# Second attention: shared sums of softplus chunks, added by VectorE ahead of the products over later keys

**Profile.** One profiled execution on the slowest core, in us unless ns is written; L12 is line 12 of the kernel. 1 busy time (PEld: TensorE's weight loads), 2 busy tenths in 40 slices (PEclk: granted clock), 3 DMA queues, 4 the chain that ended last, 5 costly groups with the idle time before them and its releaser, 6 DMA issues. The chain is left out here.

```text
span 3384.2 us, 53427 instructions
## 1 busy us (share of the span) xinstructions
PE 3265.9 (97%) x22016; PEld 2682.5 (79%) x22016; DVE 1648.6 (49%) x2662; ACT 1335.0 (39%) x2035; POOL 966.2 (29%) x610
## 2 busy tenths in 40 slices
PE   7999999999999999999999989899999999899998
PEld 6776888888778678888887868888887768888887
DVE  5887335212259853430303674544544566454453
ACT  5656323323355642332325362343324353343322
POOL 4335002444343520134443341231101342141100
PEclk9999999999999999999999999999999999999999
DMA  4201222222221023222232100212222200212221
GB/s 159 79 22 51 96 93 95 102 91 100 93 94 63 2 93 105 92 97 97 93 127 90 63 1 4 101 50 99 99 99 95 86 1 4 77 51 99 99 93 70
DMA packets 63899, 264.28 MB, mean 78 GB/s; under 512 B 17472, under 2 KB 32192, under 8 KB 35008
## 3 DMA queue, kind: packets, MB, share of 16 engines
q1 hardware_dynamic: 63680, 261.12, 22.2%
HBM read 259.01 MB, written 2.10 MB: 77 GB/s over the span
## 5 line engine op out<-in xcount | busy, mean ns | idle before, releaser
L1602 POOL TENSOR_TENSOR w_lo_f<-raw_f,w_hi_f 128x2048 fp32r<-128x2048 f32 x60 | 276.1, 4602 | 400.9 <-ACT w_hi_f L401 400.9
L413 PE MATMUL ps<-u_hi,w_hi_d 128*128 128x512 f32 (+1 forms) x768 | 290.6, 378 | 8.0 <-POOL u_lo L3084 6.2
L415 PE MATMUL ps<-u_hi,w_lo_d 128*128 128x512 f32 (+1 forms) x768 | 286.9, 374 | 0.0
L414 PE MATMUL ps<-u_lo,w_hi_d 128*128 128x512 f32 (+1 forms) x768 | 286.8, 373 | 0.0
L401 ACT ACTIVATE w_hi_f<-raw_f 128x2048 fp32r<-128x2048 f32 x64 | 122.0, 1909 | 256.6 <-PE ps L415 244.0
L413 PE MATMUL ps<-hid_hi,w_hi_f 128*128 128x512 f32 x512 | 199.2, 389 | 0.0
L414 PE MATMUL ps<-hid_lo,w_hi_f 128*128 128x512 f32 x512 | 199.2, 389 | 0.0
L415 PE MATMUL ps<-hid_hi,w_lo_f 128*128 128x512 f32 x512 | 199.2, 389 | 0.0
L728 POOL TENSOR_TENSOR w_lo_a<-raw_a,w_hi_a 128x2048 fp32r<-128x2048 f32 x28 | 128.9, 4607 | 194.2 <-ACT w_hi_a L711 194.2
L413 PEld LDWEIGHTS ps<-u_hi,w_hi_d 128*128 128x128 f32 x768 | 146.2, 190 | 36.3 <-POOL u_lo L3084 8.1
L413 PE MATMUL ps<-u_hi,w_hi_f 128*128 128x512 f32 x448 | 174.7, 390 | 0.2
(11 more groups left out here) (488 smaller groups left out, 8462.1 us busy)
## 6 DMA issues: line engine op xcount, KB each, us to landing
raw_d<-in_w SPq DMA_DIRECT2D x70, 1024.0 KB, 4.8
raw_f<-in_w SPq DMA_DIRECT2D x64, 1024.0 KB, 4.8
raw_c<-in_w SPq DMA_DIRECT2D x40, 1088.0 KB, 5.0
raw_a<-in_w SPq DMA_DIRECT2D x22, 1024.0 KB, 4.9
raw_p<-in_w SPq DMA_DIRECT2D x22, 1024.0 KB, 4.8
raw_a<-in_w SPq DMA_DIRECT2D x18, 512.0 KB, 4.9
wo_raw<-in_w SPq DMA_DIRECT2D x4, 1024.0 KB, 5.9
h<-in_x SPq DMA_DIRECT2D x8, 256.0 KB, 5.1
```

Source lines behind the costliest of these rows:

```text
L413: nc.tensor.matmul(out, w_hi, x_hi, start=start, stop=False)
L414: nc.tensor.matmul(out, w_hi, x_lo, start=False, stop=False)
L415: return nc.tensor.matmul(out, w_lo, x_hi, start=False, stop=stop)
L1602: nc.gpsimd.tensor_tensor(WF[2][:, k % 2, :], WF[0][:, k % 2, :], WF[1][:, k % 2, :].bitcast(F32), ALU.subtract).then_inc(S["w_lo"], 1)
```

**Starting point.**

- time, median of 3 runs: 3383.4 us (3379.58 to 3385.26)
- span of the profiled execution: 3384.2 us
- TensorE (PE) busy: 3265.9 us, 97%
- VectorE (DVE) busy: 1648.6 us, 49%
- ScalarE (ACT) busy: 1335.0 us, 39%
- GpSimd (POOL) busy: 966.2 us, 29%

**Computes.**

```python
def stick_breaking_attention(q, k, v):
    ...
        z = jnp.einsum('bhqd,bhkd->bhqk', qb, k).astype(jnp.float32) * scale
        past = kpos[None, :] < qpos[:, None]
        log_keep = jnp.where(past, jax.nn.log_sigmoid(-z), 0.0)
        log_later = lax.cumsum(log_keep, axis=3, reverse=True) - log_keep
        w = jnp.where(past, jnp.exp(jax.nn.log_sigmoid(z) + log_later), 0.0)
        return jnp.einsum('bhqk,bhkd->bhqd', w.astype(v.dtype), v)
```

**Patch.** VectorE gets a step `U` per head that adds masked softplus chunks which several sums share: s2 = chunk (key block 2, query block 3) + chunk (3, 3); s0 = chunk (1, 2) + chunk (2, 2); s1 = chunk (1, 3) + s2. `T` then multiplies ones by these sums: 7 + 5 + 3 + 1 = 16 blocks of 128 columns a head in 9 matmuls, where there were 20 in 10. TensorE waits for all three sums of the head at the start of `T`. `U0 U1` stand behind `G2` in the list, `U2 U3` behind `E7`.

```diff
-                "K0 A0 Z0 P0 P1 A1 P2 L0 V0 V1 L1 S0 G0 G1 S1 P3 E0 E1 K1 G2 R0 R1 T0 T1",
+                "K0 A0 Z0 P0 P1 A1 P2 L0 V0 V1 L1 S0 G0 G1 S1 P3 E0 E1 K1 G2 U0 U1 R0 R1 T0 T1",
                 "E2 W0 X0 X1 C0 G3 W1 Y0 E3 G4 R2 O0 Z1 E4 R3 X2 A2 G5 A3 G6 R4 C1 L2 X3",
-                "S2 S3 R5 L3 G7 Y1 E5 R6 X4 Y2 Y3 R7 E6 C2 E7 T2 B0 T3 X5 W2 X6 W3 C3 Y4 Y5",
+                "S2 S3 R5 L3 G7 Y1 E5 R6 X4 Y2 Y3 R7 E6 C2 E7 U2 U3 T2 B0 T3 X5 W2 X6 W3 C3 Y4 Y5",
...
+            chunk_sums = [place(f"chunk_sums{i}", 25544 + 3 * P * i, 3, P) for i in range(2)]
+
+            def later_blocks(a, c):
+                x, sums = sp[a % 2], chunk_sums[a % 2]
+                own = [(c, TB - c, C2_TRI, x[:, zcols(c)])]
+                if c == 0:
+                    return own + [(1, 1, C1_ONE, x[:, ZO[1]:ZO[1] + P]), (2, 2, C1_ONE, sums[:, 0:2, :].rearrange("p a b -> p (a b)"))]
+                if c == 1:
+                    return own + [(2, 1, C1_ONE, x[:, ZO[2]:ZO[2] + P]), (3, 1, C1_ONE, sums[:, 2, :])]
+                if c == 2:
+                    return own + [(3, 1, C1_ONE, x[:, zcols(3)])]
+                return own
...
                         if what == "T":
                             pe.wait_ge(S["sb_masked"], a + 1)
-                            x = sp[a % 2]
+                            pe.wait_ge(S["sb_sums"], 3 * (a + 1))
                             for g, cs in ZGROUPS.items():
                                 b = bank_to_fill(pe, jobs, ("later", a, g))
                                 for c in cs:
-                                    for c2 in range(c, TB):
-                                        at = ZBANK[c] + (c2 - c) * P
-                                        i = nc.tensor.matmul(ps[:, b, at:ZBANK[c] + L - c * P],
-                                                             cst[:, C2_TRI:C2_TRI + P] if c2 == c else ones, x[:, zcols(c2)],
-                                                             start=(c2 == cs[0]), stop=(c2 == TB - 1), skip_group_check=True)
+                                    blocks = later_blocks(a, c)
+                                    for q, n, w, x in blocks:
+                                        at = ZBANK[c] + (q - c) * P
+                                        i = nc.tensor.matmul(ps[:, b, at:at + n * P], cst[:, w:w + P], x, start=(c == cs[0] and q == c),
+                                                             stop=(q == blocks[-1][0]), skip_group_check=True)
                                 i.then_inc(full[b], 1)
...
+                        if what == "U":
+                            x, (s0, s1, s2) = sp[a % 2], (chunk_sums[a % 2][:, i, :] for i in range(3))
+                            dve.wait_ge(S["sb_masked"], a + 1)
+                            nc.vector.tensor_tensor(s2, x[:, ZO[2] + P:ZO[2] + 2 * P], x[:, zcols(3)], ALU.add).then_inc(S["sb_sums"], 1)
+                            nc.vector.tensor_tensor(s0, x[:, ZO[1] + P:ZO[1] + 2 * P], x[:, ZO[2]:ZO[2] + P], ALU.add)\
+                              .then_inc(S["sb_sums"], 1)
+                            dve.wait_ge(S["sb_sums"], 3 * a + 1)
+                            nc.vector.tensor_tensor(s1, x[:, ZO[1] + 2 * P:ZO[1] + 3 * P], s2, ALU.add).then_inc(S["sb_sums"], 1)
```

More of the change, by code:

```diff
@@ L160, in build @@
         EVEN = ("row_min", "exped", "den_ready", "scaled", "scaled_dve", "first_hi", "hidden_kept", "slab_used", "relu_kept", "hid_sq", "q_kept",
-                "q_ready", "k_ready", "sb_exp", "sb_abs", "sb_soft", "sb_masked", "sb_arg", "sb_weight", "centered",
+                "q_ready", "k_ready", "sb_exp", "sb_abs", "sb_soft", "sb_masked", "sb_arg", "sb_weight", "sb_sums", "centered",
                 "shifted", "gelu", "added", "w_sum", "w_mean", "scanned", "first_exp")
```

**Outcome.** Change in run time: +0.41%.

The changed kernel takes 3395.94 us, median of 7 runs (3391.94 to 3398.8), beside 3383.4 us (3379.58 to 3387.53) for the kernel before: ratio 1.0041, 95% interval 1.0030 to 1.0052. It is slower by some 12.5 us. The prediction was 3399 us, 3391 to 3406.

What follows compares the result with a forecast made beforehand. The prediction took TensorE to bound the kernel. Late starts less saved blocks, plus the clock, gave losses of 4.6 + 4.0 us a layer, 17 us in two, less about 1 us of slack: 3399 us, range 3391 to 3406.

Steps and rivals of the forecast that it cites:

- Saved blocks: Products over later keys: four blocks fewer a head save 0.89 us of TensorE, 1.8 us a pair, 7.2 us over four pairs.
- Late start: TensorE waits for VectorE's sums: products start some 4.4 us late in the first pair, 4.8 us in the second.
- The additions themselves: On VectorE, an addition of 128x128 should take about 0.31 us; the first pair's three come at about 1969.8.
- The clock in the first pair: First pair's products on TensorE, behind an idle of 5 us: the clock adds about 2 us.
- The clock in the second pair: Second pair's products on TensorE: the clock adds 1 us more.
- Slack: Little of the delay comes back on the chain between the pairs: about 1 us off 17 us in two layers.
- The way to the other side: Were the sums there before the masked chunks let TensorE start, 7.2 us gained, 3376 us; faster by over 0.2%: 0.05.

**Why the prediction was right, and where its terms were off.**

The main cause of the 12.5 us is that TensorE starts the products late. They wait for sums which VectorE, in its own order of steps, reaches late: in the traces the first pair started 4.34 us and the second 4.89 us later in each layer, 18.5 us in all, against 7.0 us that the shorter products save. Behind the longer idle time the half clock cost 7.6 us, where it cost 4.4 us before: 3.2 us more, and 14.7 us in all in the attention stage. With the wait kept and the old 20 blocks a head multiplied the kernel took 3406.3 us (ratio to the kernel before on the same chip 1.0070); with the additions kept and the wait gone, 3382.7 us (1.0006); with the change as it is but the clock held by products that were thrown away, 3387.4 us (1.0021). With the additions moved ahead in VectorE's order it took 3386.2 us (1.0012) in one order and 3393.7 us (1.0038) in another, of which more below.

- **Saved blocks: right.** Forecast 0.89 us a head, 1.8 us a pair. With the granted clock at 1.00, a pair took 7.04 us with 32 blocks and 8.78 us with 40: 1.75 us.
- **Late start: right.** Forecast 4.4 and 4.8 us from the end of the VectorE step ahead of the sums and 0.31 us an addition; measured 4.34 and 4.89. VectorE took the additions in their place in line: the first at 1966.98, right behind the reduction that ran to 1967.05, though GpSimd had masked their inputs by 1966.00. The Trainium skill, page "TensorE: Matmul & The Clock Gate", section "Architectural detail: the array is 16× 32×32, not 1× 128×128", says that VectorE's queue is strictly first in, first out; this trace agrees.
- **The additions themselves: right to count them only as delay of the sums.** Made but not awaited, they cost nothing measurable (1.0006, interval 0.9996 to 1.0015).
- **The clock in the first pair: right.** Forecast about 2 us; the pair took 9.40 and 9.06 us, 2.4 and 2.0 over 7.04, in the first layer at a granted clock of 0.50 (1.2 GHz) through its first 4.69 us, behind an idle of 5.19 us. Before, behind an idle of 0.86 us, the clock was 1.00 (2.4 GHz). The Trainium skill, page "TensorE: Matmul & The Clock Gate", section "Part 1: The HAM clock gate (the "warmup" mystery)", has these two levels, with the low one as the idle state that activity releases; the trace agrees.
- **The clock in the second pair: this term was mis-sized.** The prediction added 1 us a layer to what the half clock had cost there before. It cost 1.7 and 1.6 us in the changed kernel and 1.4 and 3.0 us in the kernel before: 0.6 us less a layer, not 1 us more. Behind the longer idle the products did begin at half clock, but they are shorter, and behind the same idle time the cost differed by more than the forecast term: behind 2.70 us the kernel before lost 1.4 us in one layer and 3.0 in the other. With a first pair that lost 4.8 us a layer for the forecast 4.6, and a second pair that lost 4.89 - 1.75 - 0.58 = 2.56 us for the forecast 4.0, the sum is 14.7 us for 17, which is what the stage shows.
- **Slack: there was none in the stage.** The prediction gave back about 1 us. From the end of the first pair's products to the last value product ahead of the second pair both kernels take 17.35 us, and from the second pair's products to the recurrence 8.12 us. The time moved by 12.5 and not by 14.7 us. In the two profiled executions what lies outside the stage differs by 2.6 us, which is within the scatter of single executions: nothing in the stage gave time back.
- **The way to the other side** (sums there before the masked chunks let TensorE start, 7.2 us gained, 3376 us) **cannot come about in this kernel, and its price left out a term.** The sums of a head are made from the same masked chunks that TensorE waits for, so a wait for all three ahead of the first block is late by the additions even when VectorE comes to them at once: 1.4 us in the first pair, of which the three additions take 1.25 us. With the starts 1.4 to 1.8 us late and the clock held, the kernel took 3382.0 us, level with the one before (0.9994, interval 0.9984 to 1.0003). In its traced stage the products gain 11.4 us (7.0 by fewer blocks, 4.4 by the clock), the late starts cost 6.4 and the end of the stage 5.9. That last term is GpSimd: it ends its scalings 58.3 to 58.4 us into the stage in both kernels and then needs 4.36 us for the masks, where it needed 2.98. Not tried was a wait ahead of the first block that reads a sum; five blocks, an estimate of 1.1 us at 0.22 us each, come before it.

Left open: with the additions directly behind the second pair's softplus, three of five executions took 3394 to 3397 us, and two 3387 us. Only the quickest has a trace. It lost 3.5 us in the stage, not 12; whether the clock, the scatter outside the stage (3240.1 to 3247.8 us over the profiled executions of all kernels) or something else made the others longer was not settled. With the first additions of the second pair later in VectorE's order ten executions took 3381.8 to 3391.0 us, but the traced stage was no shorter (140.7 us for 139.9): the end of the stage was back at 8.1 us, and the half clock cost 9.4 us for 6.5. Why that order is the faster one in measured time is therefore not shown.

**What to carry to other kernels.**

When work moves from the engine that bounds the kernel to one that is half idle, price the moment at which that engine reaches the work in its own order, not the work: here additions of 0.28 to 0.6 us made TensorE start 4.3 to 4.9 us late, since VectorE had other steps ahead of them in its order. Count the idle time that the new wait gives TensorE twice, once as delay and once as half clock behind it, and take what the clock costs as a range: here 0 to 3.0 us a pair behind 2.3 to 7.6 us of idle time. And before a stage's products are made shorter, read which engine ends the stage if they are: here GpSimd, which ends its scalings only 1.0 us ahead of the second pair's products in the kernel before.

**What the runs showed of the hardware.**

- The same idle time does not give the same clock. With the additions moved directly behind the masked softplus, the first pair began behind 2.26 us of idle time in both layers, and took 8.70 us in one layer (granted clock 0.61 in its first half) and 7.03 us in the other (1.00). Products that were thrown away held the granted clock at 1.00 through waits that were 5.2 and 7.6 us of idle time without them, and the pair then took 7.03 or 7.04 us in every case.
- One addition of 128x128 on VectorE, SBUF to SBUF, took 0.28 us in most places, beside GpSimd's scalings too, where single ones took up to 0.61 us. Beside GpSimd's masks, which add two tensors, it took 0.41 to 0.50 us. The other way, a mask of 128x128 on GpSimd took 0.41 us, and 1.33 and 0.86 us beside VectorE's scan and the operation behind it.
